# Seven products of block sums in place of eight in paired down chunks of an MLP

### Which function is being tuned?

```python
for l in range(DEPTH):                       # DEPTH = 2
    m = hybrid_mixer(x, w_in[l], w_out[l], ...)
    x = layer_norm(ALPHA * x + m, ln1_g[l], ln1_b[l])
    hdn = jnp.square(jax.nn.relu(x @ w_up[l]))            # (256, 2048) @ (2048, 8192)
    x = layer_norm(ALPHA * x + hdn @ w_down[l], ln2_g[l], ln2_b[l])   # (256, 8192) @ (8192, 2048)
```

### Which lines change?

In each quarter the down chunks go in pairs, first and second of 1024 columns together; the last two down chunks of a layer stay as they were. The first chunk of a pair works on the k tiles 0 to 7 and the second on 8 to 15, both for all 1024 columns, so four banks are open until the end of the second. A block of two token tiles by two k tiles (k and k+4) by two column chunks needs eight products of blocks; for k = 0 and k = 1 it is done in seven, on sums of blocks: VectorE forms the sums of the weights (`sum_weights`) ahead of the units that use them, the sums of the hidden features once a quarter in the third up chunk (`sum_hidden`), and the outputs from the products (`take_seven`). The sums are split into high and low parts like the weights. The first chunk of a pair has 12 units in place of eight, those of the seven products being smaller. Half of the adds of the residual's offset move from the third chunk of the MLP to the fourth.

```diff
+    FIRST = [c % NC >= MLP0 and (c % NC - MLP0) % Q_CHUNKS in (UPS, UPS + 2) and c % NC + 2 < NC for c in range(ALL)]
+    SECOND = [c > 0 and FIRST[c - 1] for c in range(ALL)]
+    PAIR_ROWS = [[2, 0, 3, 1], [8, 9, 10, 11]]
+    SEVEN_SLOTS = (1, 3)
+    PAIR_STEP = HC
+    FIRST_UNITS = [(s, part) for s in range(LOADS) for part in range(4 if s in SEVEN_SLOTS else 2)]
+    NU = [len(FIRST_UNITS) if FIRST[c] else UNITS for c in range(ALL)]
+    BASE = np.cumsum([0] + NU).tolist()
+    FREED = np.cumsum([0] + [NU[c] - (not FIRST[c]) for c in range(ALL)]).tolist()
+    PAIRS_BEFORE = [sum(FIRST[:c]) for c in range(ALL)]
+
+    def unit_slot(c, u):
+
+        return FIRST_UNITS[u] if FIRST[c] else (u // PAIR, u % PAIR)
+
+    def slot_end(c, s):
+
+        return BASE[c] + sum(unit_slot(c, u)[0] <= s for u in range(NU[c]))
+
+    def sevens_before(c, s):
+
+        return len(SEVEN_SLOTS) * PAIRS_BEFORE[c] + SEVEN_SLOTS.index(s)
...
+        sums_13 = v_r[:]
+        sums_24 = q_t[:].rearrange("p h t -> p (h t)").rearrange("p (i n) -> p i n", n=COLS)
+        early = v_r[:, 0, :].rearrange("p (w t) -> p w t", t=SEQ)
+        forms = q_t[:].rearrange("p h t -> p (h t)").rearrange("p (f w t) -> p f w t", f=4, t=P)
+        forms_hi, forms_lo = [park[:, PAIR * i:PAIR * (i + 1)].rearrange("p a n -> p (a n)").rearrange("p (f w t) -> p f w t", f=4, t=P)
+                              for i in range(2)]
+        part_a, part_b = [half[:, PAIR * i:PAIR * (i + 1), :].rearrange("p h t -> p (h t)") for i in range(2)]
...
+            s, part = unit_slot(c, u)
+            if FIRST[c] and s in SEVEN_SLOTS:
+                return (raw[:, LOAD * s:LOAD * (s + 1):2, :], sums_13, sums_24, raw[:, LOAD * s + 3:LOAD * (s + 1), :])[part]
+            at = LOAD * s + PAIR * part
+            return raw[:, at:at + PAIR, 0:WIDTH[c]]
...
+                sp.wait_ge(lo_ready, slot_end(before, s))
+                dst = raw[:, LOAD * s:LOAD * (s + 1), 0:WIDTH[c]]
+                if FIRST[c] or SECOND[c]:
+                    dst = dst.rearrange("p (a b) n -> p a (b n)", a=2)
...
-                                 w[layer, quarter, :, LOAD * s:LOAD * (s + 1), n * COLS:(n + 1) * COLS])
+                            rows, cols = slice(LOAD * s, LOAD * (s + 1)), slice(n * COLS, (n + 1) * COLS)
+                            if FIRST[c] or SECOND[c]:
+                                k, n0 = PAIR_ROWS[SECOND[c]][s], n - SECOND[c]
+                                rows, cols = slice(k, k + PAIR_STEP + 1, PAIR_STEP), slice(n0 * COLS, (n0 + 2) * COLS)
+                            load(c, s, w[layer, quarter, :, rows, cols])
...
+            def three(out, x_hi, x_lo, hi, lo, start, stop):
+
+                nc.tensor.matmul(out, x_hi, hi, start=start, stop=False)
+                nc.tensor.matmul(out, x_hi, lo, start=False, stop=False)
+                return nc.tensor.matmul(out, x_lo, hi, start=False, stop=stop)
+
+            def pair_unit(c, u, layer, quarter):
+
+                c0 = c - SECOND[c]
+                s, part = unit_slot(c, u)
+                k = PAIR_ROWS[SECOND[c]][s]
+                hi, lo = unit_hi(c, u), unit_lo(c, u)
+
+                def rows(row, t):
+                    return [act_b[:, row, a, t * P:(t + 1) * P] for a in range(2)]
+
+                def form(f, w):
+                    return forms_hi[:, f - 1, w, :], forms_lo[:, f - 1, w, :]
+
+                if FIRST[c] and s in SEVEN_SLOTS:
+                    w = SEVEN_SLOTS.index(s)
+                    start, stop = w == 0, w == len(SEVEN_SLOTS) - 1
+                    pe.wait_ge(b_ready, hidden_count(layer, quarter, k + PAIR_STEP))
+                    if (w, part) == (0, 0) and PAIRS_BEFORE[c] > 0:
+                        pe.wait_ge(seven_free, PAIRS_BEFORE[c])
+                    if (w, part) == (0, 1):
+                        pe.wait_ge(forms_lo_ready, QUARTERS * layer + quarter + 1)
+                    pe.wait_ge(lo_ready, BASE[c] + u + 1)
+                    if part == 0:
+                        three(pa[:, 0, :], *rows(k, 0), hi[:, 0, :], lo[:, 0, :], start, stop)
+                        last = three(pw[:, BANKS[c][0], :], *rows(k + PAIR_STEP, 0), hi[:, 1, :], lo[:, 1, :], False, False)
+                    elif part == 1:
+                        three(pa[:, 1, :], *form(1, w), hi[:, 0, :], lo[:, 0, :], start, stop)
+                        last = three(pa[:, 3, :], *form(3, w), hi[:, 1, :], lo[:, 1, :], start, stop)
+                    elif part == 2:
+                        last = three(pa[:, 2, :], *form(2, w), hi[:, 0, :], lo[:, 0, :], start, stop)
+                        if stop:
+                            last.then_inc(seven_full, 1)
+                        last = three(pw[:, BANKS[c][1], :], *rows(k + PAIR_STEP, 1), hi[:, 1, :], lo[:, 1, :], False, False)
+                    else:
+                        last = three(pw[:, BANKS[c + 1][0], :], *form(4, w), hi[:, 0, :], lo[:, 0, :], False, False)
+                    last.then_inc(unit_free, 1)
+                    return
+                k += PAIR_STEP * part
+                pe.wait_ge(b_ready, hidden_count(layer, quarter, k))
+                pe.wait_ge(lo_ready, BASE[c] + u + 1)
+                closes = SECOND[c] and u == NU[c] - 1
+                for i in range(2):
+                    for t in range(TT):
+                        b = BANKS[c0 + i][t]
+                        if FIRST[c] and u == 0:
+                            wait_bank(c0 + i, b)
+                        last = three(pw[:, b, :], *rows(k, t), hi[:, i, :], lo[:, i, :], FIRST[c] and u == 0, closes)
+                        if closes:
+                            last.then_inc(bank_full[b], 1)
+                if not closes:
+                    last.then_inc(unit_free, 1)
...
+                s, part = unit_slot(c, u)
+                if FIRST[c] and s in SEVEN_SLOTS and part in (1, 2):
+                    act.wait_ge(sums_ready, 2 * sevens_before(c, s) + part)

...
+                    for u in range(NU[c]):
                         split_hi(c, u)
+                        if (j % Q_CHUNKS, u) == (2, AHEAD + 2):
+                            act.wait_ge(forms_ready, QUARTERS * layer + j // Q_CHUNKS + 1)
+                            nc.scalar.activation(forms_hi, forms, ACT.Copy).then_inc(forms_split, 1)
+                        if SECOND[c] and u == RING:
+                            act.wait_ge(seven_full, PAIRS_BEFORE[c])
+                            nc.scalar.activation(part_a, pa[:, 0, :], ACT.Copy).then_inc(first_part, 1)
                         if j == 1 and u >= UNITS - TT:
...
+            def sum_weights(c, s):
+
+                dve.wait_ge(landed[s], 16 * raw_loads(c))
+                at = LOAD * s
+                n = 2 * sevens_before(c, s)
+                V.tensor_tensor(sums_13, raw[:, at + 1:at + 4:2, :], raw[:, at:at + 2, :], ALU.subtract).then_inc(sums_ready, 1)
+                dve.wait_ge(sums_ready, n + 1)
+                did(V.tensor_tensor(sums_24[:, 0, :], raw[:, at + 3, :], sums_13[:, 0, :], ALU.subtract))
+                steps.wait()
+                V.tensor_tensor(sums_24[:, 1, :], raw[:, at + 2, :], sums_24[:, 0, :], ALU.subtract).then_inc(sums_ready, 1)
+
+            def sum_hidden():
+
+                early_hi, early_lo = act_b[:, 0:2, 0, :].bitcast(F32), act_b[:, 0:2, 1, :].bitcast(F32)
+                late = hidden[:, 0:2, :]
+                did(V.tensor_tensor(early, early_hi, early_lo, ALU.add))
+                steps.wait()
+                did(V.tensor_tensor(forms[:, 0], late[:, :, P:SEQ], early[:, :, P:SEQ], ALU.add))
+                did(V.tensor_tensor(forms[:, 2], early[:, :, 0:P], early[:, :, P:SEQ], ALU.subtract))
+                steps.wait()
+                did(V.tensor_tensor(forms[:, 1], forms[:, 0], early[:, :, 0:P], ALU.subtract))
+                steps.wait()
+                V.tensor_tensor(forms[:, 3], late[:, :, 0:P], forms[:, 1], ALU.subtract).then_inc(forms_ready, 1)
+
+            def split_forms(layer, quarter):
+
+                n = QUARTERS * layer + quarter + 1
+                dve.wait_ge(forms_split, n)
+                dve.wait_ge(forms_ready, n)
+                V.tensor_tensor(forms_lo, forms, forms_hi.bitcast(F32), ALU.subtract).then_inc(forms_lo_ready, 1)
+
+            def add_part(c, n, t, part):
+
+                piece = y[:, t, n * COLS:(n + 1) * COLS]
+                if c % NC < MLP0 + Q_CHUNKS:
+                    dve.wait_ge(offset_done, TT * LOADS * (c // NC * 2 + 1))
+                    return V.scalar_tensor_tensor(out=piece, in0=piece, scalar=ALPHA, in1=part, op0=ALU.mult, op1=ALU.add)
+                return V.tensor_tensor(piece, piece, part, ALU.add)
+
+            def take_seven(c, n, step_):
+
+                if step_ == 0:
+                    dve.wait_ge(first_part, PAIRS_BEFORE[c])
+                    did(add_part(c, n - 1, 0, pa[:, 0, :]))
+                if step_ == 1:
```

(94 more changed lines are left out.)

### What did one profiled run look like?

One profiled execution on the slowest core, in us unless ns is written; L12 is line 12 of the kernel. 1 busy time (PEld: TensorE's weight loads), 2 busy tenths in 40 slices (PEclk: granted clock), 3 DMA queues, 4 the chain that ended last, 5 costly groups with the idle time before them and its releaser, 6 DMA issues.

```text
span 2399.6 us, 30068 instructions
## 1 busy us (share of the span) xinstructions
PE 2386.3 (99%) x12555; PEld 2053.6 (86%) x12555; DVE 1496.3 (62%) x2073; ACT 1122.9 (47%) x1561; POOL 25.5 (1%) x60
## 2 busy tenths in 40 slices
PE   9999999999999999999999999999999999999998
PEld 9988888888888888888899888888888888888886
DVE  6676566676555556466676765666764665565566
ACT  4545444465344344344455454444543443443443
POOL 2000000000000000000000000000000000000001
PEclk9999999999999999999999999999999999999999
DMA  9554554746656655665655555556566556656553
GB/s 327 195 194 158 176 176 162 241 151 232 196 178 197 194 184 197 193 193 184 225 171 195 174 168 183 167 186 209 157 229 198 188 192 193 193 193 190 190 189 116
DMA packets 230040, 457.98 MB, mean 191 GB/s; under 512 B 7488, under 2 KB 12912, under 8 KB 228752
## 3 DMA queue, kind: packets, MB, share of 16 engines
q1 hardware_dynamic: 228288, 444.91, 56.9%
q0 software_dynamic: 1616, 11.14, 1.2%
HBM read 452.35 MB, written 3.67 MB: 190 GB/s over the span
## 4 chain that ended last, share of the span: by engine, by line
PE 98%; DVE 1%; ACT 0%; issue 0%; DVEq 0%; ACTq 0%
PE pw L550 32%; PE pw L553 16%; PE pw L565 15%; PE pw L567 15%; PE pw L566 15%; PE pa L654 1%; PE pa L730 1%; PE pa L651 1%; PE pa L621 0%; PE pa L738 0%; PE pw L845 0%; ACT w_hi L884 0%; PE pw L590 0%; PE pa L708 0%; DVE w_lo L1145 0%; PE pa L691 0%
## 5 line engine op out<-in xcount | busy, mean ns | idle before, releaser
L1145 DVE TENSOR_TENSOR w_lo<-raw,w_hi 128x1024 fp32r<-128x1024 f32 (+1 forms) x804 | 969.5, 1223 | 631.5 <-ACT w_hi L884 624.3
L884 ACT ACTIVATE w_hi<-raw 128x1024 fp32r<-128x1024 f32 (+1 forms) x804 | 840.4, 1057 | 933.9 <-PE pw L567 501.0
L550 PE MATMUL pw<-act_a,w_hi 128*128 128x512 f32 (+1 forms) x3456 | 1066.4, 390 | 1.0 <-DVE ikw L1309 0.7
L553 PEld LDWEIGHTS pw<-act_a,w_lo 128*128 128x128 f32 x3456 | 645.5, 188 | 130.6
L553 PE MATMUL pw<-act_a,w_lo 128*128 128x256 f32 (+1 forms) x3456 | 671.2, 276 | 0.0
L550 PEld LDWEIGHTS pw<-act_a,w_hi 128*128 128x128 f32 x3456 | 527.7, 189 | 3.8 <-DVE ikw L1309 1.5
L565 PE MATMUL pw<-w_hi,act_b 128*128 128x512 f32 x1216 | 474.3, 390 | 0.1
L567 PE MATMUL pw<-w_hi,act_b 128*128 128x512 f32 x1216 | 473.2, 389 | 0.0
L566 PE MATMUL pw<-w_lo,act_b 128*128 128x512 f32 x1216 | 473.1, 389 | 0.0
L567 PEld LDWEIGHTS pw<-w_hi,act_b 128*128 128x128 f32 x1216 | 228.2, 188 | 47.7
L565 PEld LDWEIGHTS pw<-w_hi,act_b 128*128 128x128 f32 x1216 | 228.2, 188 | 47.5 <-DVE act_b L1443 0.9
(11 more groups left out here) (185 smaller groups left out, 1158.7 us busy)
## 6 DMA issues: line engine op xcount, KB each, us to landing
raw<-in_w_up_dram SPq DMA_DIRECT2D x128, 1024.0 KB, 5.3
raw<-in_w_down_dram SPq DMA_DIRECT2D x128, 1024.0 KB, 5.2
raw<-in_w_in_dram SPq DMA_DIRECT2D x124, 1024.0 KB, 5.2
raw<-in_w_out_dram SPq DMA_DIRECT2D x32, 1024.0 KB, 5.2
work<-in_ln_g_dram POOLq DMA_DIRECT2D x4, 1024.0 KB, 6.2
work<-in_ln_b_dram POOLq DMA_DIRECT2D x4, 1024.0 KB, 9.0
raw<-in_w_in_dram SPq DMA_DIRECT2D x7, 512.0 KB, 9.8
out_dram<-y SPq DMA_DIRECT2D x8, 256.0 KB, 2.3
```

The costliest lines, as they stand in the source:

```text
L550: nc.tensor.matmul(both, hi[:, i, cols], act_a[:, k, :, FROM[c]:SEQ], start=(k == 0), stop=False)
L553: last = nc.tensor.matmul(pw[:, b, n_tok:2 * n_tok], lo[:, i, cols], act_a[:, k, 0, FROM[c]:SEQ], start=False, stop=(k == KT - 1))
L884: nc.scalar.activation(unit_hi(c, u)[:, i:PAIR, :], raw_unit(c, u)[:, i:PAIR, :], ACT.Copy) \
L1145: V.tensor_tensor(unit_lo(c, u)[:, i:PAIR, :], raw_unit(c, u)[:, i:PAIR, :], unit_hi(c, u)[:, i:PAIR, :].bitcast(F32), ALU.subtract).then_ ...
```

### How long did it take before?

| what | value |
|---|---|
| time, median of 3 runs | 2402.02 us (2401.87 to 2402.25) |
| time of the profiled execution | 2401.31 us |
| span of the profile | 2399.6 us |
| TensorE busy (matmuls) | 2386.3 us, 99% |
| VectorE busy | 1496.3 us, 62% |
| ScalarE busy | 1122.9 us, 47% |
| granted TensorE clock, mean | 0.999 |
| matmuls of the token chunks (lines 565 to 567) of one product, mean | 389 to 390 ns |
| weight loads of 1 MB for the down chunks | 128, 5.2 us from issue to landing |

### What was expected?

TensorE was taken to bound the kernel: 2402 - 19.0 (matmuls dropped) + 13.6 (weight-sum stalls) + 10.4 (activation-sum stalls) + 1 (second pairs) = 2408 us, range 2396 to 2417.

### What happened to the run time?

Change in run time: +0.15%.

The changed kernel took 2405.47 us (median, 2404.71 to 2406.14) against 2401.97 us before (2401.53 to 2402.57): a ratio of 1.0015, 95% interval 1.0009 to 1.0021. It is 3.5 us slower, although TensorE has 84 matmuls fewer.

What follows compares the result with a forecast made beforehand.

Steps and rivals of the forecast that it cites:

- 84 matmuls at an interval of 0.227 us: Down chunks, 14 pairs: two block products of three matmuls dropped from each, all on the path setting the end, saving 19.0 us.
- the weight sums take 2.6 us against 0.9 us of slack: First pair of each quarter: sums ahead of the third unit's weight subtraction stall TensorE 1.7 us, 8 times, 13.6 us.
- the sums of the hidden features take 2.3 us against about 1 us: Third up chunk: sums behind the hidden activations stall TensorE about 1.3 us, 8 times, 10.4 us.
- thin margins in the second pair of a quarter: Sums there follow four short adds and should just fit; seven-product units take only 1.36 us each; 1 us allowed in all.
- The lengths of VectorE's operations: VectorE's sums priced at 1.22 us per 1024-element operation, 0.68 us per 512-element one (0.60 apart), about 0.04 us per dependence.
- strongest way to the other side: Activation sums fit their slack, weight sums stall under 1 us: 8 us stall against 19 saved, about 2391 us; faster given 0.20.

### Why was the prediction right, and where its sum was off?

The kernel became slower because the sums of blocks were put directly in front of the weight subtraction that TensorE needs next, at the two points of every quarter where VectorE has just been held by the hidden activations. TensorE stood still 16 times, which cost 23.8 us; the matmuls left out gave 18.8 us. Another 1.35 us at most came from spreading the adds of the residual's offset over two chunks; the three make 3.65 us, against the measured 3.5 us. With the same instructions, but the sums elsewhere in VectorE's program, the kernel took 2381.67 us, 23.8 us less than the changed kernel and 20.1 us less than the one before (2401.79 us beside it). So the cause is the order, not VectorE's load: it was busy for 1705.0 us in the order as written and 1703.9 us with the sums moved.

Point by point:

- Forecast: 84 matmuls at an interval of 0.227 us are worth 19.0 us. The difference between pairs with eight products (2400.44 us) and the seven products with all sums well placed (2381.67 us) is 18.8 us. The step held. Reckoned at the matmuls' recorded 389 ns it would have been 32.7 us, and the forecast some 2394 us, faster than before: overlapping matmuls are priced by the interval of their starts. The Trainium skill (Perfetto Trace Analysis, "Identifying the Most-Contended Engine") warns that the busy share of matmuls is a bad measure of how close a kernel is to the engine's limit, because they are pipelined. The trace agrees: 99% in the order as written and with the sums moved, 23 us of span apart.
- Forecast: the weight sums take 2.6 us against 0.9 us of slack and stall TensorE 1.7 us in the first pair of each of 8 quarters, 13.6 us in all. The trace shows 2.58 us of sums, and moving these sums alone, ahead of the hidden activations, gave 13.0 us, 1.62 us each time. The step held.
- Forecast: the sums of the hidden features take 2.3 us against about 1 us and stall 1.3 us, 8 times, 10.4 us. The trace shows 2.32 us, and moving them alone, two units later, gave 10.4 us. The mean is right, the single ones differ: against the kernel with these sums moved, the up chunks of a quarter took 1.2 us longer in six quarters and 1.7 us in the first quarter of each layer, where VectorE also has adds of the residual's offset ahead of the hidden features. The slack of about 1 us was read from no row that the forecast names; by these differences from 2.32 us it was 1.1 us in the six quarters and 0.6 us in the two.
- Forecast: 1 us for thin margins in the second pair of a quarter. There was no wait there; this term was too large by 1 us.
- Left out: the change also moves half of the adds of the residual's offset to another chunk, and the sum has no term for it. In pairs with all eight products, with this move in place, the kernel took 2400.44 against 2401.79 us, 1.35 us less, within the uncertainty of no change. The traces place about 1.1 us of it: the up chunks of the first quarter, from the first matmul after the transposes of the hidden rows to the first of the down chunks, took 50.8 us before and 50.3 us with the adds spread, in each of the two layers, while the down chunks of that quarter took 87.05 and 87.06 us in the first layer. Before, one of these adds stood on VectorE ahead of the step that frees the first bank TensorE needs next, and TensorE started 0.15 us after that bank was free; with the adds spread it was free 0.51 us ahead of need. The move was not tried alone. This term and the one above, 2.35 us, are nearly all of the difference between the forecast of 2408 and the measured 2405.5 us.
- The lengths of VectorE's operations came from rows of the kernel before (0.68 us for 512 elements, 1.22 us for 1024), and the new ones had them: 0.69 and 1.22 us. The Trainium skill (VectorE: DVE Perf Modes, "The TRN2 errata") gives (N + 151)/0.96 ns for a float32 `tensor_tensor` of N elements, 691 ns at 512; at 1024 that is, as an estimate from this formula, 1224 ns. The trace agrees, with 0.69 and 1.22 us.

The forecast's strongest way to the other side was that the sums of the hidden features would fit into their slack and the weight sums stall TensorE by under 1 us, for about 2391 us. It did not come about in the order as written. The slack lay in VectorE's program one unit earlier for the weight sums and two units later for the sums of the hidden features.

### What carries over to other kernels?

When work is moved from a saturated engine to one that is 62% busy, look at what stands next in that engine's program at each place where the work is put, and at how long the saturated engine's supply lasts there; the mean share says nothing about it. Put such work where the helper engine waits for something anyway, ahead of a known wait (as the weight sums here), or behind the operations that are urgent (as the sums of the hidden features). And price overlapping matmuls by the interval between their starts, or the gain looks 1.7 times as large as it is (32.7 against 19.0 us here).

### What did the runs show of the hardware?

A wait of TensorE costs more than the idle time that the profile puts down. The eight waits for the first weight sums add up to 11.0 us in the table of waits, but the kernel without them was 13.0 us faster: each hides the 0.16 us by which matmuls would have overlapped (recorded at 0.39 us, started 0.227 us apart), and the second matmul after it started 0.08 us later than in a steady stream. The loads of the down chunks, most of them with rows of 4 KB in place of 2 KB, took 5.7 us to land in place of 5.2 us (medians), and no wait of an engine for them is recorded: they are issued a chunk ahead.
